# Layer 1's modulation in layer 0's gate/up stage, a ring of five weight slots, and two weight sums on GpSimd

### What does this kernel compute?

```python
def trunk_layer(x, cond, p, ctx):
    sh1, sc1, g1, sh2, sc2, g2 = jnp.split(jax.nn.silu(cond) @ p['w_ada'] + p['b_ada'], 6, axis=-1)
    h = rmsnorm(x, p['norm1_g']) * (1 + sc1) + sh1
    ...                       # three mixers -> mix
    x = x + g1 * mix
    h2 = rmsnorm(x, p['norm2_g']) * (1 + sc2) + sh2
    gu = h2 @ p['ffn_w_gu']
    x = x + g2 * ((jax.nn.silu(gu[..., :D_FF]) * gu[..., D_FF:]) @ p['ffn_w_down'])
    return x, (ckv, krope, st_f, st_b)
```

### What was edited?

Layer 1's modulation is cut into 96 items (48 columns, each in two halves of 512 elements, the second half starting from the sum of the first). They are done by VectorE in chunks 2 to 21 of layer 0's gate/up stage, five a chunk at five places of its program, and loaded by SyncE's queue; nothing of them is left in the down stage, and GpSimd's queue brings no weights any more. Their buffers take the place of two of the seven slots of `wr`, whose blocks now go round a ring of five: from chunk 1 on, a block waits for the product five places before it in the sequence of all chunks (for the first five, chunk 0's product of the same place). The down stage uses the ring of five where it had four slots. The third and fourth weight sums move from VectorE to GpSimd for chunks 2 to 21 in both layers. The activation row is loaded and put through SiLU in two halves, by ScalarE in chunks 1 and 11.

```diff
--- before.py
+++ after.py
@@ -290,9 +290,11 @@
         s8 = ExitStack()
         sb("s8_at", [P, 2 * KC * P], F32, s8)
         gs_up = sb("gs_up", [P, 8, 2, HALF], F32R, s8)
-        crow_f = sb("crow_f", [P, 2, D_MODEL], F32, s8)
-        wada_f = sb("wada_f", [P, 2, D_MODEL], F32, s8)
-        dots = sb("dots", [P, D_MODEL], mybir.dt.bfloat16, s8)
+        s8.close()
+        s8 = ExitStack()
+        sb("s10_at", [P, 2 * KC * P + 3 * 2 * KH * HALF + 5 * 2 * KH * P], F32, s8)
+        crow_f = sb("crow_f", [P, 2, KH * P], F32, s8)
+        wada_f = sb("wada_f", [P, 2, KH * P], F32, s8)
         s8.close()
         s9 = ExitStack()
         sb("s9_at", [P, 2 * KC * P], F32, s9)
@@ -385,7 +387,19 @@
 
             return 7 * f + order_of(f).index(i) + 1
 
-        SLOT = {i: n for n, i in enumerate(ORDERS[1])}
+        RING = 5
+
+        def w_slot(f, i):
+
+            return order_of(0).index(i) if f == 0 else (nth(f, i) - 8) % RING
+
+        def d_slot(st):
+
+            return (7 * (FC - 1) + st) % RING
+
+        def slot_free(n):
+
+            return n + (1 if n < RING else 8 - RING)
 
         def raw_count(f):
 
@@ -437,6 +451,16 @@
 
         def combined_nth(name, k):
             return added_nth(name, k)
+
+        ITEMS = 2 * 48
+
+        def items_at(f, place):
+
+            if 2 <= f <= 11:
+                n = 5 * (f - 2) + place
+                return (n,) if n < ITEMS // 2 else ()
+            n = ITEMS // 2 + 5 * (f - 12) + place - 1
+            return (n,) if f >= 12 and ITEMS // 2 <= n < ITEMS else ()
 
         def part_of(st):
 
@@ -811,13 +835,34 @@
                     c = 4 + 2 * (f % 2)
                     sp.dma_start(acts[f].rearrange("p (j n) -> p j n", j=2), z[:, c:c + 2, HALF:TOK]).then_inc(g_out[f % 2].sem, 16)
 
+                def load_half(n):
+
+                    h, m = n // 48, n % 48
+                    if n % 48 == 0:
+                        if h:
+                            sp.wait_ge(adao_used.sem, LATE + n)
+                        else:
+                            sp.wait_ge(f_pr.sem, f_pr.at(l, 7))
+                        sp.dma_start(crow_f[:, :, :], crow_d[:, :, h * KH * P:(h + 1) * KH * P]).then_inc(crow_o_in.sem, 16)
+                    elif n >= 2:
+                        sp.wait_ge(adao_used.sem, LATE + n - 1)
+                    sp.dma_start(wada_f[:, n % 2], wada_c[:, m, h * KH * P:(h + 1) * KH * P]).then_inc(next_in[n % 2].sem, 16)
+
                 for f in range(FC):
 
                     if f >= 1 and f + 2 < FC:
                         sp.wait_ge(f_wlo.sem, f_wlo.at(l, low_nth(f, 4)))
                         load_raw(f + 2)
-                    if f:
-                        store(f - 1)
+                    for place in range(5):
+                        if l + 1 < DEPTH:
+                            for n in items_at(f, place):
+                                if n + 2 < ITEMS:
+                                    load_half(n + 2)
+                        if f and place == 0:
+                            store(f - 1)
+                    if f == 1 and l + 1 < DEPTH:
+                        load_half(0)
+                        load_half(1)
 
                 def load_d(st):
 
@@ -853,8 +898,6 @@
                         load_g(st - 2)
                     if st == 3:
                         store(FC - 1)
-                        if l + 1 < DEPTH:
-                            sp.dma_start(crow_f[:, :, :], crow_d).then_inc(crow_o_in.sem, 16)
                     if st % FC == 6:
                         if st == 6:
                             for i in range(2):
@@ -1388,7 +1431,7 @@
                         ks = slice(k * P, (k + 1) * P)
                         for n, (w, a) in enumerate(((0, 0), (0, 1), (1, 0))):
                             for j in range(2):
-                                mm = MM(ps[:, bank + j, 0:QC], wr[:, SLOT[i], w, ks], t[:, a, k, j * QC:(j + 1) * QC],
+                                mm = MM(ps[:, bank + j, 0:QC], wr[:, w_slot(f, i), w, ks], t[:, a, k, j * QC:(j + 1) * QC],
                                         start=(first and k == 0 and n == 0), stop=(k == KH - 1 and n == 2), skip_group_check=True)
                     mm.then_inc(f_pr.sem, 1)
 
@@ -1419,7 +1462,7 @@
                         os_ = slice(o * P, (o + 1) * P)
                         for v, (w, a) in enumerate(((0, 0), (0, 1), (1, 0))):
                             for e in range(2):
-                                mm = MM(ps[:, D_BANK[2 * o + e], 0:QC], wr[:, st % 4, w, os_], g_slot(n)[:, a, e * QC:(e + 1) * QC],
+                                mm = MM(ps[:, D_BANK[2 * o + e], 0:QC], wr[:, d_slot(st), w, os_], g_slot(n)[:, a, e * QC:(e + 1) * QC],
                                         start=(f == 0 and v == 0), stop=(f == FC - 1 and v == 2))
                         if f == FC - 1 and o < 3:
                             mm.then_inc(f_o.sem, 1)
@@ -1805,8 +1848,8 @@
                         src = sums_of(f, SUM_OF[i])
                         act.wait_ge(f_s.sem, f_s.at(l, 2 * f + (1 if i in (5, 6) else 2)))
                     if f:
-                        act.wait_ge(f_pr.sem, f_pr.at(l, nth(f - 1, i)))
-                    A(wr[:, SLOT[i], 0, :], src, ACT.Copy).then_inc(f_whi.sem, 1)
+                        act.wait_ge(f_pr.sem, f_pr.at(l, slot_free(nth(f, i) - 8)))
+                    A(wr[:, w_slot(f, i), 0, :], src, ACT.Copy).then_inc(f_whi.sem, 1)
 
                 for n in range(16, 24):
                     if n + 2 < 24:
@@ -1897,11 +1940,8 @@
                 def d_high(st):
 
                     act.wait_ge(d_in[st % 4].sem, d_in[st % 4].at(l, d_landed(st)))
-                    if st >= 4:
-                        act.wait_ge(f_pr.sem, f_pr.at(l, 7 * FC + st - 3))
-                    else:
-                        act.wait_ge(f_pr.sem, f_pr.at(l, nth(FC - 1, ORDERS[1][st])))
-                    A(wr[:, st % 4, 0, :], d_raw(st), ACT.Copy).then_inc(f_whi.sem, 1)
+                    act.wait_ge(f_pr.sem, f_pr.at(l, slot_free(7 * (FC - 1) + st)))
+                    A(wr[:, d_slot(st), 0, :], d_raw(st), ACT.Copy).then_inc(f_whi.sem, 1)
 
                 def g_high(n):
 
@@ -1920,15 +1960,15 @@
                     if following:
                         weight_high(f + 1, 5)
                     silu1(f)
+                    if l + 1 < DEPTH and f in (1, 11):
+                        act.wait_ge(crow_o_in.sem, 32 if f == 1 else 48)
+                        A(crow_f[:, :, :], crow_f[:, :, :], ACT.Silu).then_inc(crow_o_ok.sem, 1)
                     if following:
                         for i in (2, 7, 3):
                             weight_high(f + 1, i)
 
                 for st in range(STEPS_D):
                     d_high(st)
-                    if st == 8 and l + 1 < DEPTH:
-                        act.wait_ge(crow_o_in.sem, 32)
-                        A(crow_f[:, :, :], crow_f[:, :, :], ACT.Silu).then_inc(crow_o_ok.sem, 1)
                     if st < FC:
                         g_high(st)
                     elif FC + 2 <= st < 2 * FC + 2:
@@ -2462,7 +2502,7 @@
                     if src is None:
                         src = sums_of(f, SUM_OF[i])
                     dve.wait_ge(f_whi.sem, f_whi.at(l, nth(f, i)))
-                    TT(wr[:, SLOT[i], 1, :], src, wr[:, SLOT[i], 0, :].bitcast(F32), ALU.subtract).then_inc(f_wlo.sem, 1)
+                    TT(wr[:, w_slot(f, i), 1, :], src, wr[:, w_slot(f, i), 0, :].bitcast(F32), ALU.subtract).then_inc(f_wlo.sem, 1)
 
                 dve.wait_ge(x_back.sem, x_back.at(l, 16))
                 def residual(dst, bank0, gate, sem, last):
@@ -2572,6 +2612,34 @@
                     dve.wait_ge(f_ev.sem, f_ev.at(l, evicted_nth(f, "c21")))
                     dve.wait_ge(f_cp.sem, f_cp.at(l, copied_nth(f, "sg1")))
                     TT(g, g, v_sg1, ALU.mult).then_inc(f_ev.sem, 1)
+
+                def next_modulation(n):
+
+                    h, m = n // 48, n % 48
+                    if n == 0:
+                        dve.wait_ge(vec_in.sem, vec_in.at(l + 1, 16))
+                    if m == 0:
+                        dve.wait_ge(crow_o_ok.sem, 2 + h)
+                    dve.wait_ge(next_in[n % 2].sem, 16 * (n // 2 + 1))
+                    for s in range(2):
+                        if s:
+                            own.settle()
+                        else:
+                            dve.wait_ge(adao_used.sem, LATE + n)
+                        at0 = mods[:, l + 1, m, s:s + 1] if h else vecs[:, V_BADA + m:V_BADA + m + 1]
+                        ins = V.tensor_tensor_reduce(z[:, :, KH * P:HALF], wada_f[:, n % 2, :].rearrange("p (c n) -> p c n", c=KC),
+                                                     crow_f[:, s, :].rearrange("p (c n) -> p c n", c=KC), 1.0, at0,
+                                                     ALU.mult, ALU.add, mods[:, l + 1, m, s:s + 1])
+                        if s:
```

(57 more changed lines are left out.)

### Where does the old version spend its time?

The page is one execution under the profiler, slowest core; times in us unless marked ns, Lnnn a source line. Parts: engine busy times, 40 slices in busy tenths (PEclk is TensorE's granted clock), DMA queues, the critical chain, the costliest instruction groups (busy, mean ns, idle before and its releaser), DMA issues.

```text
span 3411.0 us, 49405 instructions
## 1 busy us (share of the span) xinstructions
PE 3207.2 (94%) x20482; PEld 2902.6 (85%) x20482; DVE 1959.9 (57%) x3055; ACT 1185.4 (35%) x1940; POOL 491.7 (14%) x374
## 2 busy tenths in 40 slices
PE   5999999999699999987989999999997999999999
PEld 4998766669599999987979987666696999999999
DVE  5894745547865555489645947455416555554432
ACT  3222445552432232232132224455525322223321
POOL 0010322222011111101000103222220111111000
PEclk7997999999799999999999979899998999999999
DMA  6310000015222222377531100000210222223642
GB/s 262 97 36 1 12 5 5 3 74 189 85 72 77 78 78 78 122 245 258 161 118 47 36 1 13 4 5 3 81 72 33 90 61 76 78 78 127 191 143 98
DMA packets 98670, 280.76 MB, mean 82 GB/s; under 512 B 9424, under 2 KB 12944, under 8 KB 93968
## 3 DMA queue, kind: packets, MB, share of 16 engines
q1 hardware_dynamic: 91536, 252.44, 22.2%
q0 software_dynamic: 6912, 25.17, 2.6%
HBM read 227.60 MB, written 49.98 MB: 81 GB/s over the span
## 4 chain that ended last, share of the span: by engine, by line
PE 77%; DVE 13%; ACT 4%; DMA 4%; issue 2%; POOL 0%; SPq 0%; DVEq 0%; ACTq 0%
PE ps L1391 28%; PE ps L913 11%; PE ps L1422 10%; PE ps L1304 7%; DVE dots L2670 3%; DVE dots_o L2489 2%; PE ps L1269 2%; PE ps L1138 2%; PE ps L1291 2%; PE ps L1290 2%; PE ps L1292 2%; DMA wada_f<-wada_c 2%; PE ps L1080 1%; PE ps L1040 1%; DVE pmx L2379 1%
## 5 line engine op out<-in xcount | busy, mean ns | idle before, releaser
L1391 PE MATMUL ps<-t_low,wr 128*128 128x288 f32 x4224 | 582.4, 300 | 20.7 <-ACT diag L1860 10.8
L1391 PEld LDWEIGHTS ps<-t_low,wr 128*128 128x128 f32 x4224 | 576.6, 192 | 22.0 <-issue 16.6
L1391 PE MATMUL ps<-t_up,wr 128*128 128x288 f32 x3168 | 440.1, 300 | 19.1 <-DVE t_up L2517 10.8
L1391 PEld LDWEIGHTS ps<-t_up,wr 128*128 128x128 f32 x3168 | 432.5, 192 | 24.0 <-issue 14.7
L913 PE MATMUL ps<-a_hi,w_halves 128*128 128x384 f32 x1992 | 411.9, 338 | 13.9 <-DVE a_lo L2034 6.2
L1422 PE MATMUL ps<-gs_low,wr 128*128 128x288 f32 x2688 | 367.6, 298 | 22.3 <-DVE z L2659 10.2
L1422 PEld LDWEIGHTS ps<-gs_low,wr 128*128 128x128 f32 x2688 | 360.9, 190 | 28.2 <-DVE wr L2637 13.9
L913 PEld LDWEIGHTS ps<-a_hi,w_halves 128*128 128x128 f32 x1992 | 349.2, 188 | 24.7 <-DVE a_lo L2034 8.1
L2379 DVE TENSOR_REDUCE pmx<-ps 128x1 f32<-128x384 f32 (+1 forms) x400 | 213.7, 542 | 175.3 <-PE ps L1269 171.4
L1304 PE MATMUL ps<-pt,va 128*128 128x512 f32 (+1 forms) x608 | 302.2, 579 | 0.0
L2465 DVE TENSOR_TENSOR wr<-z,wr 128x512 fp32r<-128x512 f32 x228 | 181.9, 799 | 187.9 <-ACT wr L1809 187.9
(11 more groups left out here) (308 smaller groups left out, 4518.2 us busy)
## 6 DMA issues: line engine op xcount, KB each, us to landing
f_raw<-wdn SPq DMA_DIRECT2D x176, 256.0 KB, 3.7
acts<-z SPq DMA_DIRECT2D x44, 576.0 KB, 7.1
f_raw<-wgu SPq DMA_DIRECT2D x24, 1024.0 KB, 6.0
wada_f<-wada_c POOLq DMA_DIRECT2D x48, 512.0 KB, 3.9
z<-wgu SPq DMA_DIRECT2D x20, 1024.0 KB, 6.4
w_raw<-win SPq DMA_DIRECT2D x32, 512.0 KB, 3.8
gs_low<-acts SPq DMA_DIRECT2D x56, 288.0 KB, 3.4
wada_o<-wada_b SPq DMA_DIRECT2D x24, 512.0 KB, 4.3
```

The source lines that it names most:

```text
L1391: mm = MM(ps[:, bank + j, 0:QC], wr[:, SLOT[i], w, ks], t[:, a, k, j * QC:(j + 1) * QC], start=(first and k == 0 and n == 0), stop=(k == K ...
```

### How fast was the old version?

| | before |
|---|---|
| time, median of 3 runs | 3414.81 us (3406.81 to 3417.32) |
| the profiled execution's own time | 3412.83 us |
| its span in the trace | 3411.0 us |

### Did it help?

Run time went up by 10.5%.

The changed kernel takes 3772.18 us (median of 4 runs, 3770.51 to 3778.34) against 3414.57 us before; the ratio is 1.1055, 95% interval 1.1032 to 1.1077. It is 358 us slower. The forecast was 192 us slower.

The account below looks back on a forecast made before the run. TensorE was taken to set the gate/up stages' time; waits of 138 + 104 us less a gain of 50 gave +192 us, and a little on top if VectorE slows: 3610 us, 8 times in 10 between 3550 and 3690.

Parts of the forecast that it names:

- The gain: Layer 0's down stage, rid of the modulation's dots, runs at the pace of layer 1's and ends 50 us earlier.
- The waits: Gate/up stages: evictions hold products 6, 7 and 4, leaving TensorE idle for 138 us in layer 0, 104 in layer 1.
- product 7: Gate/up: its wait for the eviction `middle` costs 44 us in layer 0, with an item before it, and 10 in layer 1.
- The two sums on GpSimd: Gate/up stages: the two sums given to GpSimd lie off the waiting paths; a little on top if they slow VectorE.
- Net 242 - 50 = +192 us: Whole kernel: idle waits of 242 us in both gate/up stages, less the down stage's gain of 50, make 192 us slower.
- 3.2 us per product of 24: Gate/up stage: TensorE's price per product, read from 3480 matmuls of layer 0 in one unbroken piece of 464.23 us.

### Why was the prediction right about the waits and 162 us short of the time?

The main cause of the 358 us: with five weight slots instead of seven, ScalarE can round a weight of the next chunk only when the product five earlier has ended, and VectorE, which works strictly in program order, stands before that weight's low part with the PSUM evictions that the very next products need queued behind it. TensorE waits for three evictions in every chunk (in layer 1 one of the three waits is only 0.4 us), and after almost every long wait its matmuls run slow for a while. With the evictions moved ahead of those low parts (two items of a chunk change their place with them), and everything else of the change kept, the kernel took 3380.97 us instead of 3772.18; with the ring of five alone, without the moved modulation and without sums on GpSimd, it took 3795.13 us.

- *The gain.* Forecast: layer 0's down stage shortens by 50 us when the modulation's dots leave it. Measured: from 334 to 287 us, 48. Right.
- *The waits.* Forecast: products 6, 4 and 7 are each held by an eviction, for 138 us in layer 0 and 104 in layer 1, 242 in all. Measured in the waits of the changed kernel: 47.6 + 46.6 + 50.4 = 145 and 47.6 + 45.3 + 8.3 = 101, 246 in all. Right, term by term, within 6 us. The 6 us too few for product 7 in layer 0 are the item before `middle`: a half-length dot takes 0.75 us, near the estimate of 0.8, but 1.63 where GpSimd makes a weight sum at the same time. The Trainium skill, SBUF — State Buffer, section Terms, has VectorE and GpSimd take turns at one pair of ports; the trace agrees, with dots of 0.75 and 1.63 us.
- *The two sums on GpSimd.* Forecast: off the path. TensorE never waited for them, only for the item's dot that they slowed. With the ring alone and all sums on VectorE, `upper` came 3.5 us late instead of 2.3, so that part of the change even saved time in this order of the program.
- *The step that failed.* "Net 242 - 50 = +192 us" counted a wait as the idle time alone and kept every matmul at its price of before, 3.2 us per product of 24. Behind a wait of 2.3 us a block of 48 took mostly 8.0 to 8.2 us instead of 6.4. TensorE's busy time for the same matmuls rose by 167 us over the two gate/up stages, and the forecast was short by 162. The range, up to 3690 us, had no room for it.

Why the matmuls were slow: the granted clock. In the changed kernel two blocks of 48 matmuls in one chunk of layer 1, the first behind a wait of only 0.4 us, the second behind one of 2.27 us (stretch in us, its length, PE, PEld, DVE, ACT and POOL busy with counts, then the clock):

```profile
3318.70:3325.34 6.64, 6.63 (x48) 6.40 (x48) 1.43 (x2) 2.05 (x4) 2.24 (x2) 1.00 0.16 62
3327.60:3335.78 8.18, 8.16 (x48) 7.92 (x48) 1.36 (x2) 0.63 (x1) 1.35 (x1) 0.79 0.00 0
```

The first ran at 2.4 GHz (1.00) throughout; the second has a mean of 0.79, a part of it at 1.2 GHz, and took 1.54 us longer. Its transfers stood still and the other engines did no more than beside the first, so traffic is no explanation. From chunk 1 on the matmuls ran slow behind 95 of the two stages' 100 waits of 2.2 us or more, and behind none of the 22 waits of 0.4 to 0.7 us; why five were spared stays open. The test was to put 18 matmuls whose results nobody reads into each long wait from chunk 2 on: the waits stayed as long, the granted clock over the two stages rose from 0.85 and 0.90 to 0.98 and 0.99, and with 1800 matmuls more the kernel took 3650.12 us, 122 less. The products' busy time fell from 1131.2 to 999.5 us, so 132 of the 167 us are the clock. Of the other 36, some 29 are restarts: at the full clock a block of 48 behind a wait took 6.64 us against 6.40 in an unbroken run, 0.24 for each of 122 waits, an estimate from these rows. The rest was not taken apart further; chunks 0 and 1, which had no extra matmuls, are in it. The Trainium skill, TensorE: Matmul & The Clock Gate, section HAM oscillation, tells of a kernel that pays for a fallen clock at every tile because TensorE waits between tiles; this trace agrees, with a clock of 0.79 behind a wait in chunk after chunk, here with waits of 2.3 us, shorter than those the section tells of.

What misled the forecast: before, TensorE ran 3480 matmuls in one unbroken piece, and the price of a matmul was read from it. Such a price holds only as long as the piece stays unbroken. The page of before held a hint, though not a clear one: two of its slices with idle time (TensorE busy at 6 and 7 tenths) show a granted clock of 7 and 8 tenths, another at 7 tenths busy shows 9. The sum had no term for it.

### What carries over to other kernels?

When a ring of buffers is shortened, look not only at whether the producers still keep up on average (VectorE was busy for about half of layer 0's stage) but at what stands behind the newly blocked instruction in the same engine's program: here evictions that were ready waited behind a low part that was not, and putting the evictions first turned a kernel 10.5% slower than before into one 0.95% faster. When a change breaks up a long unbroken run of matmuls, price each wait at its length plus the slow matmuls behind it; here 247 us of idle time came with 167 us more of busy time.

### What was not expected of the hardware?

Waits of little more than 2 us (mostly 2.3, at most 3.5), many of them right behind 6.6 us of matmuls at the full clock, were enough for the granted clock to fall, behind 95 of 100 of them: per wait about 1.5 us more for the next 48 matmuls (8.18 against 6.64 us). A wait of 0.4 us left the block behind it at 6.64 us and 1.00. Filling the 2.3 us with matmuls that do nothing useful kept the clock up and made the kernel 122 us faster than leaving TensorE idle.
